# Up-projections of two MLPs as 512-column matmuls, with a final norm that leaves GpSimd

### Which function is being tuned?

```python
# first model, layers i = 0, 1; mod = silu(c) @ ada_w[i] + ada_b[i], in six parts
h = rmsnorm(x, norm_g[i, 1]) * (1.0 + scale_c) + shift_c
y = jnp.square(jax.nn.relu(h @ mlp_w1[i])) @ mlp_w2[i]      # 1024 -> 4096 -> 1024
x = x + gate_c * y
...
# second model, layers i = 0, 1
u = causal depthwise conv of width 3 over tokens (h @ w_up) + conv_b   # 1024 -> 5632
gate, val = jnp.split(u, 2, axis=-1)
x = x + (jax.nn.silu(gate) * val) @ w_down                   # 2816 -> 1024
...
return x * rsqrt(mean(x * x) + 1e-6) * final_norm
```

### Which lines change?

- `mlp`, TensorE: `cols_wide` takes the place of `cols_chunk` for units 2 to 15 of both MLPs, into banks 4 and 5 for even and 6 and 7 for odd units. `sum_part` and `row_gate` then have no bank of their own: they use the pair that the running unit does not use (`other`), after the up-projections of units 6 (gate), 9, 12 and 15 (sums) in the first MLP; in the second, the gate stays ahead of unit 14. The next unit waits until VectorE has read the result. Units 0 and 1 are turned into banks 6 and 7.
- `mlp`, ScalarE and VectorE: ScalarE copies the low half out of PSUM (`m_l`), VectorE adds the high half (`m_u`), then makes relu times value in one instruction (`m_sq`); ScalarE copies the high part, VectorE makes the low part as before. The conditioning steps start at unit 2 instead of 1.
- `ffn`, VectorE: in the last group the `lo` of the layer's last chunk comes behind the gate's taps instead of ahead of them.
- The end: ScalarE takes a square root (with a table load ahead of the squares), VectorE the reciprocal and one Newton step in four small instructions, scales in two halves, and SP stores four times 256 KB. GpSimd's last instruction is that of norm 7.

```diff
-ADA_IN_MLP = {u: (2, 3, 3)[(u - 1) % 3] for u in range(1, 13)}
+ADA_IN_MLP = {u: (2, 3, 3)[(u - 2) % 3] for u in range(2, 14)}
@@ SyncE, the end @@
             for t in range(TT):
-                sp.wait_ge(fin_done, 1 + t)
-                sp.dma_start(out_d[t * P:(t + 1) * P, :], xn[:, t, :]).then_inc(out_in, 16)
-            sp.wait_ge(out_in, 16 * TT)
+                for n in range(2):
+                    half = slice(n * 512, (n + 1) * 512)
+                    sp.wait_ge(fin_done, 1 + 2 * t + n)
+                    sp.dma_start(out_d[t * P:(t + 1) * P, half], xn[:, t, half]).then_inc(out_in, 16)
+            sp.wait_ge(out_in, 16 * 2 * TT)
@@ GpSimd @@
-            for k in range(5, 9):
+            for k in range(5, 8):
                 norm(k)
@@ ScalarE, mlp @@
                 for u in range(UNITS):
                     par = u % 2
-                    act.wait_ge(*((fc_tr, 2 * layer + u + 1) if u < 2 else multiplied(mlp_up(c0, u))))
                     if u >= 2:
-                        act.wait_ge(hid_done, B + u - 1)
-                    act.activation(m_r[:, par, :], ps[:, 4 + par, :], ACT.Relu).then_inc(relu_done, 1)
+                        act.wait_ge(*multiplied(mlp_up(c0, u)))
+                        act.wait_ge(mu_done, B + u - 1)
+                        act.activation(m_l[:, par, :, :], ps[:, 4 + 2 * par:6 + 2 * par, T:2 * T], ACT.Copy)\
+                            .then_inc(ml_done, 1)
...
-                    act.wait_ge(relu_done, B + u + 1)
+                    act.wait_ge(sq_done, B + u + 1)
...
-                    act.activation(high, four(m_r[:, par, :]), ACT.Square).then_inc(sqh_done, 1)
+                    act.activation(high, four(m_sq[:, par, :]), ACT.Copy).then_inc(sqh_done, 1)
@@ ScalarE, the end @@
             ffn(1, C_F1)
+            act.preload_act_table_set("sqrt_and_others")
             for n in range(4):
                 square(X_F1, n)
+                if n % 2:
+                    t = n // 2
+                    act.wait_ge(ssq_done, ssq_before(8) + n + 1)
+                    act.wait_ge(eps_done, t + 1)
+                    act.activation(rstd[:, 4 + t:5 + t], ssq[:, 2 + t:3 + t], ACT.Sqrt, bias=ssq[:, 8 + t:9 + t])\
+                        .then_inc(root_done, 1)
@@ VectorE, mlp @@
                 for u in range(UNITS):
                     par = u % 2
-                    dve.wait_ge(relu_done, B + u + 1)
-                    dve.tensor_tensor(m_sq[:, par, :], m_r[:, par, :], m_r[:, par, :], ALU.mult).then_inc(sq_done, 1)
+                    if u < 2:
+                        dve.wait_ge(fc_tr, 2 * layer + u + 1)
+                        dve.tensor_copy(m_u[:, par, :], ps[:, 6 + u, :]).then_inc(mu_done, 1)
+                    else:
+                        dve.wait_ge(ml_done, (UNITS - 2) * layer + u - 1)
+                        dve.tensor_tensor(m_u[:, par, :].rearrange("p (f t) -> p f t", f=2),
+                                          ps[:, 4 + 2 * par:6 + 2 * par, 0:T], m_l[:, par, :, :], ALU.add)\
+                            .then_inc(mu_done, 1)
+                    dve.wait_ge(mu_done, B + u + 1)
+                    dve.scalar_tensor_tensor(m_sq[:, par, :], m_u[:, par, :], 0.0, m_u[:, par, :], ALU.max, ALU.mult)\
+                        .then_inc(sq_done, 1)
...
-                        if u == 4:
+                        if u == 5:
                             row_gate(1)
                             part = part + 1
-                        elif u > 4 and u % 3 == 1:
-                            finish_part(part, 6)
+                        elif u > 5 and u % 3 == 2:
+                            finish_part(part, 4 + 2 * par)
@@ VectorE, ffn @@
-                    if g < GROUPS - 1:
-                        lo(c)
+                    lo(c if g < GROUPS - 1 else c - 1)
...
                     if 0 < g < GROUPS - 1:
-                        lo(c)
+                        if g < GROUPS - 2:
+                            lo(c)
                         c += 1
@@ VectorE, the end @@
             for t in range(TT):
-                for b in (2 * t, 2 * t + 1):
-                    add_plain(Y_F1, b)
-                norm_mean(8, t)
-                dve.wait_ge(rstd_done, TT * 8 + t + 1)
-                dve.scalar_tensor_tensor(xn[:, t, :], x[:, t, :], rstd[:, t:t + 1], acc[:, :], ALU.mult, ALU.mult)\
-                    .then_inc(fin_done, 1)
+                add_plain(Y_F1, 2 * t)
+                dve.wait_ge(ssq_done, ssq_before(8) + 2 * t + 1)
+                dve.tensor_scalar(ssq[:, 8 + t:9 + t], ssq[:, t:t + 1], EPS, None, ALU.add).then_inc(eps_done, 1)
+                dve.wait_ge(eps_done, t + 1)
+                add_plain(Y_F1, 2 * t + 1)
+                dve.wait_ge(ssq_done, ssq_before(8) + 2 * t + 2)
+                mean, inverse, step = ssq[:, 4 + t:5 + t], rstd[:, 6 + t:7 + t], rstd[:, 8 + t:9 + t]
+                link(dve.tensor_tensor(mean, ssq[:, 8 + t:9 + t], ssq[:, 2 + t:3 + t], ALU.add))
+                dve.wait_ge(root_done, t + 1)
+                link(dve.reciprocal(inverse, rstd[:, 4 + t:5 + t]))
+                link(dve.scalar_tensor_tensor(step, inverse, inverse, mean, ALU.mult, ALU.mult))
+                link(dve.tensor_scalar(step, step, -0.5, 1.5, ALU.mult, ALU.add))
+                link(dve.tensor_tensor(rstd[:, t:t + 1], inverse, step, ALU.mult))
+                for n in range(2):
+                    half = slice(n * 512, (n + 1) * 512)
+                    dve.scalar_tensor_tensor(xn[:, t, half], x[:, t, half], rstd[:, t:t + 1], acc[:, half], ALU.mult,
+                                             ALU.mult).then_inc(fin_done, 1)
@@ TensorE, mlp @@
                 for u in range(2, UNITS):
-                    if layer == 0 and u == 5:
-                        row_gate(1)
-                    if layer == 0 and u > 5 and u % 3 == 2:
-                        sum_part(u // 3 + 4, 6)
+                    other = 6 - 2 * (u % 2)
                     if layer == 1 and u == UNITS - 2:
-                        row_gate(3)
-                    pe.wait_ge(relu_done, B + u - 1)
-                    cols_chunk(mlp_up(c0, u), 4 + u % 2, (lambda: turn(layer, 1)) if u == 2 else None)
+                        pe.wait_ge(mu_done, B + u)
+                        row_gate(3, other)
+                    if layer == 0 and u >= 7 and u % 3 == 1:
+                        pe.wait_ge(mod_done, u // 3 + 4)
+                    if layer == 1 and u == UNITS - 1:
+                        pe.wait_ge(mod_done, ROW_GATES[3] + 1)
+                    if u >= 3:
+                        pe.wait_ge(mu_done, B + u - 1)
+                    cols_wide(mlp_up(c0, u), 4 + 2 * (u % 2), (lambda: turn(layer, 1, 6)) if u == 2 else None)
+                    if layer == 0 and u >= 6 and u % 3 == 0:
+                        pe.wait_ge(mu_done, B + u)
+                        if u == 6:
+                            row_gate(1, other)
+                        else:
+                            sum_part(u // 3 + 3, other)
                     if u < UNITS - 1:
                         down(u - 2)
```

More of the change, by code:

```diff
@@ L1192, in row_gate @@
                     half = slice(j * 512, (j + 1) * 512)
-                    last = dve.tensor_tensor(row[:, half], row[:, half], ps[:, 6 + j, :], ALU.subtract)
+                    last = dve.tensor_tensor(row[:, half], row[:, half], ps[:, bank + j, :], ALU.subtract)
                 last.then_inc(mod_done, 1)
@@ L1458, in mlp @@
                     if layer == 0 and u in ADA_IN_MLP:
-                        if u == 4:
+                        if u == 5:
                             row_gate(1)
                             part = part + 1
-                        elif u > 4 and u % 3 == 1:
-                            finish_part(part, 6)
+                        elif u > 5 and u % 3 == 2:
+                            finish_part(part, 4 + 2 * par)
                             part = part + 1
-                        steps(part * KT + (0, 2, 5)[(u - 1) % 3], ADA_IN_MLP[u])
-                    if layer == 0 and u == 13:
-                        finish_part(part, 6)
+                        steps(part * KT + (0, 2, 5)[(u - 2) % 3], ADA_IN_MLP[u])
                     if layer == 0 and u == 14:
+                        finish_part(part, 4)
                         lambda_products()
@@ L1471, in mlp @@
                         steps(11 * KT + 2 * (u - 3), 2)
-                    if layer == 1 and u == UNITS - 2:
+                    if layer == 1 and u == UNITS - 3:
                         row_gate(3)
```

23 lines of the change are left out of this document (15 added, 8 removed).

### What did one profiled run look like?

One profiled execution on the slowest core, in us unless ns is written; L12 is line 12 of the kernel. 1 busy time (PEld: TensorE's weight loads), 2 busy tenths in 40 slices (PEclk: granted clock), 3 DMA queues, 4 the chain that ended last, 5 costly groups with the idle time before them and its releaser, 6 DMA issues.

```text
span 1364.3 us, 18715 instructions
## 1 busy us (share of the span) xinstructions
PE 1327.8 (97%) x7720; PEld 1138.5 (83%) x7720; DVE 985.0 (72%) x1149; ACT 691.1 (51%) x908; POOL 81.6 (6%) x146
## 2 busy tenths in 40 slices
PE   6999999999999999999999999999999999999996
PEld 2797898988877899998898778988898977888885
DVE  4998887886897877556874445788886445788885
ACT  3733554444657654444534444565555455666552
POOL 0212111110112000000000000000000000000000
PEclk9999999999999999999999999999999999999998
DMA  9896498885681576554465434455554632355530
GB/s 375 352 350 222 159 348 296 295 315 203 252 319 41 200 258 247 197 188 168 167 214 190 155 126 153 155 211 188 188 195 153 217 112 93 124 195 206 191 148 31
DMA packets 46693, 279.66 MB, mean 205 GB/s; under 512 B 5328, under 2 KB 5712, under 8 KB 19600
## 3 DMA queue, kind: packets, MB, share of 16 engines
q1 hardware_dynamic: 33696, 231.57, 46.6%
q0 software_dynamic: 12912, 46.90, 9.2%
HBM read 277.40 MB, written 1.05 MB: 204 GB/s over the span
## 4 chain that ended last, share of the span: by engine, by line
PE 78%; DVE 14%; issue 3%; ACT 2%; DMA 2%; SPq 1%; POOL 0%; DVEq 0%; POOLq 0%; ACTq 0%
PE ps L1834 28%; PE ps L2015 10%; PE ps L1894 6%; PE ps L1997 6%; PE ps L1998 5%; PE ps L1999 5%; PE ps L1933 5%; PE ps L2013 4%; DVE acc L1106 3%; DVE w_lo L1096 3%; DMA early_a<-in_ada_w 1%; ACT w_hi L660 1%; PE ps L1916 1%; PE ps L2018 1%; DVE acc L1121 1%
## 5 line engine op out<-in xcount | busy, mean ns | idle before, releaser
L1096 DVE TENSOR_TENSOR w_lo<-raw,w_hi 128x2048 fp32r<-128x2048 f32 x209 | 475.9, 2289 | 148.5 <-ACT w_hi L660 147.7
L660 ACT ACTIVATE w_hi<-raw 128x2048 fp32r<-128x2048 f32 x209 | 397.5, 1909 | 145.9 <-PE ps L1834 94.8
L1997 PE MATMUL ps<-h_both,w_hi 128*128 128x256 f32 x768 | 218.8, 285 | 0.5 <-DVE g_q L1353 0.5
L1998 PE MATMUL ps<-h_both,w_hi 128*128 128x256 f32 x768 | 217.4, 283 | 0.0
L1999 PE MATMUL ps<-h_both,w_lo 128*128 128x256 f32 x768 | 217.3, 283 | 0.0
L2015 PE MATMUL ps<-h_both,w_hi 128*128 128x512 f32 x576 | 200.3, 396 | 0.3 <-issue 0.3
L1834 PE MATMUL ps<-w_hi,h_both 128*128 128x512 f32 x592 | 169.1, 392 | 0.0
L1997 PEld LDWEIGHTS ps<-h_both,w_hi 128*128 128x128 f32 x768 | 146.4, 191 | 2.1 <-DVE g_q L1353 0.6
L1998 PEld LDWEIGHTS ps<-h_both,w_hi 128*128 128x128 f32 x768 | 146.5, 191 | 1.5 <-issue 0.5
L1999 PEld LDWEIGHTS ps<-h_both,w_lo 128*128 128x128 f32 x768 | 146.5, 191 | 0.0
L2013 PE MATMUL ps<-h_both,w_lo 128*128 128x256 f32 x504 | 140.6, 279 | 0.0
(11 more groups left out here) (327 smaller groups left out, 1919.7 us busy)
## 6 DMA issues: line engine op xcount, KB each, us to landing
raw<-in_stream SPq DMA_DIRECT2D x209, 1024.0 KB, 4.9
ada<-in_ada_w POOLq DMA_DIRECT2D x80, 512.0 KB, 6.2
ada<-in_ada_w SPq DMA_DIRECT2D x4, 512.0 KB, 5.7
early_hi<-in_ada_w SPq DMA_DIRECT2D x4, 512.0 KB, 12.9
early_lo<-in_ada_w SPq DMA_DIRECT2D x4, 512.0 KB, 12.9
row<-in_gate_b POOLq DMA_DIRECT2D x4, 512.0 KB, 5.5
x<-in_x SPq DMA_DIRECT2D x1, 1024.0 KB, 9.0
early_a<-in_ada_w SPq DMA_DIRECT2D x2, 512.0 KB, 15.7
```

What stands on the lines that cost most here:

```text
L660: act.activation(w_hi[:, s, :], raw[:, s, :], ACT.Copy).then_inc(hi_done[s], 1)
L1096: dve.tensor_tensor(w_lo[:, s, :], raw[:, s, :], w_hi[:, s, :].bitcast(f32), ALU.subtract)\
L1997: pe.matmul(out, wh, h_hi[:, kt, :], start=kt == 0, stop=False)
L1998: pe.matmul(out, wh, h_lo[:, kt, :], start=False, stop=False)
```

### How long did it take before?

| | us |
|---|---|
| runs: median (lowest to highest of 3) | 1367.96 (1367.72 to 1370.9) |
| the profiled execution's own time | 1366.08 |
| its span, first to last instruction | 1364.3 |
| TensorE busy | 1327.8 |
| VectorE busy | 985.0 |
| ScalarE busy | 691.1 |
| GpSimd busy | 81.6 |
| mean granted TensorE clock, share of full | 0.992 |

### What happened to the run time?

| | before | after |
|---|---|---|
| median of all runs beside each other | 1367.96 us (1366.87 to 1371.84, 5 runs) | 1359.08 us (1357.86 to 1363.51, 5 runs) |
| profiled execution, its span | 1366.08, 1364.3 us | 1358.29, 1356.5 us |
| TensorE, VectorE busy | 1327.8, 985.0 us | 1322.9, 1007.2 us |

The account below looks back on a forecast made before the run. TensorE, busy 97% of the span, was taken as the bound, with its few gaps and the end. Terms 4.8 + 0.8 + 1.2 + 4.0 = 10.8 us off 1367.96 gave 1357.2 us, range 1354 to 1363.

Parts of the forecast that it names:

- Wide up-projections: Both MLPs on TensorE: 28 chunks go from 5.76 to 5.59 us, 4.8 us less.
- Rival 2: MLP chunks: TensorE's time goes by columns, so wide chunks save nothing; 1362.0 us, chance 0.06.
- Work behind them: MLP units: VectorE gets one more 128x512 instruction; costed at nothing, with cover of 7 us for `w_lo`, 12 for `hid_lo`.
- Rival 4: First MLP: VectorE takes 36.2 us per three units, without the new wait for the sum; 1368 us, chance 0.03.
- Rival 3: First MLP: VectorE becomes the bound, three units take 37.4 us with the new wait; 1372.8 us, slower, chance 0.04.
- The moved sums and gates: First MLP: three TensorE waits of 0.27 us at the sums go, 0.8 us less; the moved gate costs nothing.
- The moved `lo`: End of the first feed-forward layer: TensorE's late start at the last group's split goes, 1.2 us less; second layer 0.
- The end: Final norm and stores: SP through 0.4 earlier, GpSimd's DRAIN no longer last; 1364.3 becomes 1360.3, 4.0 us less.
- Rival 1: Kernel's end: GpSimd's DRAIN belongs to the program's end, still 3.6 us behind SP; 1360.8 us, chance 0.10 with rival 5.
- rival 5: Kernel's end: it changes nothing, as the square root's handovers are long; 1361 us, chance 0.10 together with rival 1.

Follow-up runs that it names:

- the split kernel: Changed kernel with the MLPs' matmul of 512 columns written as two of 256 on the same weights, 448 matmuls more: 1362.98 us, ratio 0.9965.
- the experiment that brought it back: Changed kernel with one more GpSimd instruction, a 128x1 product nothing reads, waiting for the last half of the output: 1363.66 us, ratio 0.9976.
- the kernel with the MLPs' part alone: Kernel before with only the MLPs' part of the diff (with table of steps, banks and gates): 1362.38 us, ratio 0.9966.
- that with one store: Changed kernel with one store of 128x1024 per tile, behind the second half, in place of two halves: 1359.74 us, ratio 0.9942.
- the kernel with the shorter end: Changed kernel, constant added after the last addition, final halves made together on ScalarE and VectorE, each stored from its own queue: 1359.39 us, ratio 0.9936.

### Why was the prediction right, and where not?

- *Wide up-projections*, 4.8 us: 2.2 in each MLP, 4.5. Right in cause, and a little too large: 0.17 is the difference of two rounded chunks, and the mean is 0.16. Rival 2 fell with the split kernel.
- *Work behind them*, nothing: right, no matmul of the MLPs waits for VectorE. Slack was nearly the right word for VectorE's waits: one more instruction of 0.69 us in each of the 16 units of the first MLP left all of them at their pace but the last, and cost 1.85 us there. Rival 4 had three units at 36.2 us, and they take 33.65. Rival 3 did not come either, but is reached with 1.4 us more of VectorE work in a unit; that its price then came near was luck.
- *The moved sums and gates*, 0.8: the waits went. The term was mis-sized, since a sum in its new place keeps a changeover of 0.10 (three give 0.5) and the gate costs 0.1 more: 0.4 in all, by the first MLP's 2.6 less the chunks.
- *The moved `lo`*, 1.2: measured 1.18 and, alone, 1.18.
- *The end*, 4.0: 3.5. Its parts: SP was to go on 2.64 - 0.7 = 1.94 after the last issue, and it took 2.06; the root 0.29 and its handover 0.1, where 0.24 was taken; and a step that I had not walked through, the constant ahead of the last addition, 0.3. Rival 1 fell with the DRAIN at 1165.4 and with the experiment that brought it back, and rival 5 with SP's end at 1356.3.
- *"Between"*, for which the prediction had no term: some 1 us is lost in the differential attention. I had asked of every moved step who waits behind it, but not what the parts that stay, now 2 us earlier, need from DMA engines that are full. The mechanism was read off the trace; that the change makes it more frequent is likely and not shown.
- The two traces understate the gain by the 0.6 us lost up to the first MLP. Of that, 1.4 are lost at 109 us, where the trace of before had the smallest gap of 14, and nothing in the change moves it. The median, carried along from that trace, was forecast at 1357.2 and measured at 1359.08: 1.9 us of the 10.8 did not come. By the traces the errors have one sign (0.3 in the chunks, 0.4 in the sums, 0.5 at the end, 1.1 between), and nothing made up for them.

### What carries over to other kernels?

On a TensorE that is never idle, fewer and wider instructions pay by their number, 10 to 11 ns each here, if another engine has room for the sums behind; measure that room by putting work in, since the edge was near and the fall behind it steep. Look at what stands behind the last store: an engine's DRAIN can be the end of a kernel, and the cure is to give that engine no late instruction. And where two halves of a tile are stored, stagger them: making both at once, with a queue for each, gave back in the landing what it won in the arithmetic here.

### What did the runs show of the hardware?

- GpSimd's DRAIN ends 7.83 to 7.85 us after its last instruction in all 14 traces, whether that took 0.55 or 0.19 us, and whether it lies at 1165 or at 1353 us.
- Pauses of TensorE of 2.82 and 3.25 us were followed by a granted clock of 0.57 or 0.50 for 4 to 6 us, and then cost nearly as much again. At shorter pauses it depends: 1.88 us in the kernel with the MLPs' part alone and 1.89 us in that with one store were followed by 16 transposes in 2.83 and 3.09 us in place of 1.97; in the kernel with the shorter end 1.87 us were followed by transposes at full pace, and after 1.81 us in the kernel after the clock stayed.
- A conditioning load of 512 KB, issued 7.95 us ahead of its need in 11 executions, landed after 7.25 to 10.0 us, with the DMA engines busy for the whole of that stretch (share 1.00, 405 GB/s in the kernel after).
